# Eight instead of ten gate panels between the GLA steps of a two-layer decoder step

**Profiler page.** The page is one execution under the profiler, slowest core; times in us unless marked ns, Lnnn a source line. Parts: engine busy times, 40 slices in busy tenths (PEclk is TensorE's granted clock), DMA queues, the critical chain, the costliest instruction groups (busy, mean ns, idle before and its releaser), DMA issues.

```text
span 1773.4 us, 33242 instructions
## 1 busy us (share of the span) xinstructions
PE 1726.9 (97%) x12738; PEld 1623.4 (92%) x12738; DVE 1094.3 (62%) x2085; ACT 799.5 (45%) x1548; POOL 783.3 (44%) x510
## 2 busy tenths in 40 slices
PE   7989999999999999999999999999999999999998
PEld 6886998889999999999988779978899999999998
DVE  3767785465688438528637678835548872683472
ACT  5443214564566336426434332336645652462352
POOL 2324452533456447446333334435234663564452
PEclk9999999999999999999999999999999999999999
DMA  5222234214323323413123223341323233234212
GB/s 162 77 78 72 78 78 136 59 37 131 103 65 96 108 60 96 121 41 90 52 79 83 62 77 82 93 129 48 108 81 88 72 105 99 60 98 114 59 50 81
DMA packets 263303, 151.06 MB, mean 85 GB/s; under 512 B 15910, under 2 KB 255594, under 8 KB 263146
## 3 DMA queue, kind: packets, MB, share of 16 engines
q1 hardware_dynamic: 262968, 148.86, 30.0%
q10 hardware_dynamic: 178, 0.07, 0.0%
HBM read 141.53 MB, written 7.37 MB: 84 GB/s over the span
## 4 chain that ended last, share of the span: by engine, by line
PE 78%; DVE 15%; ACT 4%; issue 3%; DMA 0%; ACTq 0%; POOL 0%; DVEq 0%
PE prod L1488 36%; PE prod L1544 8%; PE prod L1545 8%; PE prod L1546 8%; PE prod L1432 2%; PE prod L1433 2%; PE prod L1434 2%; PE aux L1903 1%; PE aux L1891 1%; PE aux L1866 1%; DVE aux L2678 1%; DVE scores L2846 1%; DVE scores_s L2863 1%; ACT w_hi L2042 1%; DVE q_rows L2448 1%
## 5 line engine op out<-in xcount | busy, mean ns | idle before, releaser
L1927 POOL TENSOR_TENSOR w_lo<-w_raw,w_hi 128x1024 fp32r<-128x1024 f32 (+2 forms) x160 | 369.1, 2307 | 704.8 <-ACT w_hi L2042 692.5
L2042 ACT ACTIVATE w_hi<-w_raw 128x1024 fp32r<-128x1024 f32 (+2 forms) x159 | 162.1, 1019 | 290.6 <-PE prod L1488 247.7
L1488 PE MATMUL prod<-in_hi,w_hi 128*128 128x288 f32 x1024 | 234.9, 311 | 4.2 <-DVE wga_rows L2501 3.9
L1488 PE MATMUL prod<-in_hi,w_lo 128*128 128x288 f32 x1024 | 220.9, 297 | 0.0
L1488 PE MATMUL prod<-in_lo,w_hi 128*128 128x288 f32 x1024 | 220.3, 297 | 0.0
L1488 PE MATMUL prod<-mid_hi,w_hi 128*128 128x288 f32 x960 | 207.7, 298 | 2.2 <-DVE mid_lo L2437 2.2
L1544 PE MATMUL prod<-t_hi,ff_hi 128*128 128x288 f32 x704 | 208.6, 296 | 1.1 <-ACT in_sum L2113 0.6
L1545 PE MATMUL prod<-t_lo,ff_hi 128*128 128x288 f32 x704 | 207.9, 295 | 0.0
L1546 PE MATMUL prod<-t_hi,ff_lo 128*128 128x288 f32 x704 | 207.1, 294 | 0.0
L1488 PE MATMUL prod<-mid_lo,w_hi 128*128 128x288 f32 x960 | 206.3, 296 | 0.0
L1488 PE MATMUL prod<-mid_hi,w_lo 128*128 128x288 f32 x960 | 206.3, 296 | 0.0
(11 more groups left out here) (332 smaller groups left out, 3765.3 us busy)
## 6 DMA issues: line engine op xcount, KB each, us to landing
w_raw<-in_w_in SPq DMA_DIRECT2D x72, 512.0 KB, 3.9
ff_gate<-in_w_ffn_gu SPq DMA_DIRECT2D x44, 512.0 KB, 5.2
ff_up<-in_w_ffn_gu SPq DMA_DIRECT2D x44, 512.0 KB, 4.0
w_raw<-in_w_ffn_down SPq DMA_DIRECT2D x32, 512.0 KB, 3.8
w_raw<-in_w_o SPq DMA_DIRECT2D x16, 512.0 KB, 3.8
w_raw<-in_w_ffn_down SPq DMA_DIRECT2D x16, 384.0 KB, 3.3
k_pages<-in_cache_k SPq DMA_DIRECT2D x32, 128.0 KB, 2.1
v_pages<-in_cache_v SPq DMA_DIRECT2D x32, 128.0 KB, 2.1
```

Of the source, the lines that this page charges most:

```text
L1488: ins = e.matmul(slot(g)[:, h, :], w[:, slot_w, i * P:(i + 1) * P], a[:, i, h * HALF:(h + 1) * HALF], start=first, stop=last)
L1927: e.tensor_tensor(w_lo[:, p % 2, 0:n], w_raw[:, p % RAW_RING, 0:n], w_hi[:, p % 2, 0:n].bitcast(F32), ALU.subtract).then_inc(w_lo_done, 1)
L2042: e.activation(w_hi[:, p % 2, 0:n], w_raw[:, p % RAW_RING, 0:n], ACT.Copy).then_inc(w_hi_done, 1)
```

**Timings so far.**

| | before |
|---|---|
| median of 3 runs | 1774.15 us (1773.51 to 1775.15) |
| profiled execution | 1775.16 us |
| its span in the profile | 1773.4 us |
| TensorE matmul busy | 1726.9 us (97%) |
| VectorE busy | 1094.3 us (62%) |
| ScalarE busy | 799.5 us (45%) |
| GpSimd busy | 783.3 us (44%) |
| granted TensorE clock, mean | 0.995 |

**Reference program.**

```python
for l in range(DEPTH):
    q, k, v, qi, ki, wi, gq, gk, gv, la, gr, ga, gb = proj(rms_norm(h, norm1_g[l]), pos)
    attn_o = dsa_attention(q, qi, wi, pos, ki, topk, gather)
    gla_o, s_fin = gla_recurrence(gq, gk, gv, la, state)
    h = tail(h, attn_o, gla_o, gr, ga, gb)
...
def merge_and_ffn(...):
    g_out = rms_norm(gla_o, gla_on_g).reshape(B, T, GLA_V_W) * jax.nn.silu(gr)
    merged = jax.nn.sigmoid(gate_a) * (attn_o @ w_oa) + jax.nn.sigmoid(gate_b) * (g_out @ w_ob)
    x = x + merged @ w_o
    ...
```

**Change tried.** The border between the two woven stretches moves by two panels. `gta` panels 4 and 5 are multiplied between the items of the attention stretch and no longer between the GLA items; each stretch spreads its new number of parts over the same items by the same weights. Nothing else differs.

```diff
 RAW_RING = 3
-GLA_PANELS = 10
+GLA_PANELS = 8
 TOPK_EACH = 2
```

**Estimate beforehand.** TensorE was taken to bound both stretches almost everywhere, so only its idle time could change. Per layer 3 us lost and 5 us won gave 2 us, 4 us in both layers: 1770 us, range 1763 to 1779.

**After the run.** Slower: a run takes 0.85% more time than it did.

| | before | after |
|---|---|---|
| median | 1773.51 us (5 runs) | 1789.04 us (1786.47 to 1791.21, 5 runs) |
| ratio | | 1.0085, 95% interval 1.0072 to 1.0099 |
| span of the profiled execution | 1773.4 us | 1787.3 us |
| VectorE busy | 1094.3 us | 1105.0 us |

The kernel became 15.5 us slower. To see where, the second layer is cut at four marks that both traces have; "due" is the change in panel matmuls seen in the stretch times 0.134 us (a run of 576 of them takes 77.04 us in the chain of before).

The account below looks back on a forecast made before the run.

Parts of the forecast that it names:

- VectorE's time was taken as fixed: Between GLA steps: VectorE busy about 5.9 us of each 6.18 us sample round, TensorE needing about 5.35 us after the move.
- The GLA steps: GLA stretch of each layer: with a fifth of the filler gone, TensorE's waits were to cost 3 us per layer.
- the rounds over the sample's states: GLA stretch, four sample rounds per layer: TensorE was to wait some 0.5 us in each.
- the prompt tiles: GLA stretch: VectorE has more room in these steps; 1 us of waits added for them and the first top-k rounds.
- The front: Start of the attention stretch: more filler and VectorE released earlier were to remove 1.5 us of waits per layer.
- the two waits for the sample's mask and its copied keys: Start of the attention stretch: two TensorE waits of 0.9 us, hanging on VectorE's mask and ScalarE's copies.
- The attention's gain: Prompt's attention: 3 to 4 of 5 us of TensorE waits per layer were to go, with twelve panels replacing ten.
- The late transposes: Prompt's attention: transposed weights come late six times, 3.5 us per layer, most of which was expected to go.
- The way to the slower side: VectorE paces the whole GLA stretch, waits 6 us per layer; attention wins only 2 us; 1782 us; chance of slower 0.19.

**Why the prediction was wrong.**

**The outcome.** 1770 us was forecast, some 4 us less than before, with 1763 to 1779 us as the range; the kernel took 1789.04 us, 15.5 us more. The main cause: with two panels less between the GLA steps, VectorE's in-order queue sets the pace there and at the front of the attention stretch (from the GLA norm's first sum to the first key transposes). Its work also grew at the same time, since GpSimd's roundings, in which it makes the low weight parts, now fell on VectorE's operations. With the top-k search cut to 128 columns, eight panels took 1766.59 us and ten 1768.08 us: without VectorE's load the move costs nothing.

**VectorE's time was taken as fixed, and that step failed most.** About 5.9 us of VectorE work per 6.18 us round over the sample's states were read off the kernel before, and waits of 0.5 us in four rounds were worked out from it. But the state adds went from 7.3 to 13.8 us in both layers and the GLA norm products from 7.0 to 10.1 us. The long ones, 1.98 to 2.97 us each, were held until a rounding of GpSimd ended, and ended about 0.6 us after it; in the kernel before no add had met a rounding. With GpSimd's low part of the `gr` and `gta` panels cut to 128 of 1024 columns the eight-panel kernel took 1778.54 us, 10.5 of the 15.5 us less, while the same cut in the ten-panel kernel left it at 1773.17 us. With the add reading one input from PSUM, and GpSimd's work untouched, it took 1781.12 us, and the adds fell to 5.5 us. The Trainium skill, page "SBUF — State Buffer", section "Who interferes with whom", says that a VectorE instruction with two SBUF inputs contends with a GpSimd instruction that reads SBUF. The same page of the Trainium skill, section "Summary: rules for kernel authors", says that the second of the two to issue is blocked until the first finishes. The traces agree on who waits: the add begun under a rounding took 2.49 us, one with its second input in PSUM 0.69 us, and a GpSimd product begun under an add took 1.48 us in place of 1.03 us. By the profile's times they differ in two details: the held adds ended 0.55 us after the rounding, sooner than the 0.69 us that a whole add takes, and the longest add, issued 0.1 us ahead of a rounding while an earlier GpSimd operation ran, was held by that later rounding too.

**The GLA steps: 3 us per layer forecast, 4.1 us found, but at another place.** 2 us were put into the rounds over the sample's states and 1 us into the prompt tiles, whose steps were said to leave VectorE more room. No such waits appeared in the sample rounds: TensorE ran ahead of VectorE there. In the last prompt tile, ahead of these rounds, TensorE waited 3.1 us for GLA's masked scores, which stood in VectorE's queue behind five top-k rounds; VectorE had been busy for 6.84 of 8 us there in the kernel before. About 5 us of the 15.5 remain when GpSimd's low parts are cut short, with this wait still at 2.9 us in the first layer: that is the queue's own length, top-k rounds ahead of what TensorE needs.

**The front was to gain 1.5 us and lost 5.3 us.** The step held that VectorE, released earlier, would shrink the two waits for the sample's mask and its copied keys. These did shrink, from 3.7 to 1.4 us in both layers, but ahead of them TensorE waited 3.3 us for the root of the GLA norm, where the lateness from the sample rounds came due: from 256 to 274 us VectorE was busy for 17.27 of 18.1 us. Behind the waits for the masked scores and for the root the granted clock was low in the first layer, 0.79 and 0.60 in windows of 8 us (six panel matmuls took 1.27 and 1.44 us there, against 0.79 to 1.07 us in the chain of the kernel before); in the second layer it was low behind the first wait only.

**The attention's gain: 3 to 4 us per layer forecast, about 1 found.** The late transposes did go, from 7.1 to 1.2 us in both layers. But new waits came in their place, 2.8 us in both layers for the low part at the merge, and with the top-k search cut to 128 columns eight panels are only 1.5 us under ten, a difference within the spread of their runs. A wait that goes from a list isn't yet time won.

**The way to the slower side was named, but priced too low.** It had VectorE pacing the whole GLA stretch with 6 us of waits per layer, and the attention winning 2 us back, at 1782 us. That VectorE would pace was right; GpSimd's roundings falling on its operations were not in it.

**What to carry to other kernels.**

Before taking filler away from the engine that paces, ask which engine takes over, and don't carry its instruction times over as constants: operations that another engine can hold up change their length when the schedule shifts. Look also at what stands ahead in that engine's queue: the first wait of 3 us came where VectorE had been busy for 6.84 of 8 us, not where it was for 7.59. Moving a fixed amount of work from a stretch where the next engine is that full to one with idle time wins at most that idle time, and can lose more. When VectorE and GpSimd work side by side on a path that matters, let VectorE's second input come from PSUM: eight adds went from 13.8 to 5.5 us, and the kernel from 1789.04 to 1781.12 us.

**What was not expected of the hardware.**

An operation of VectorE that GpSimd holds up costs nothing while VectorE has room: with eight panels and the top-k search cut to 128 columns the state adds took 14.2 us, against 13.8 us with the full search, and no wait of TensorE hung on them. And two weight panels multiplied in one piece ahead of the attention, with ten left in it, made the kernel slower still, 1801.76 us: TensorE then waited 3.3 us for VectorE to empty PSUM and 4.0 us for ScalarE, behind a weight load issued late. Filler helps only if its own inputs and its emptying keep up.
